# The norm of y moved inside a scan chunk on ScalarE, and the waits of the scan put in another order

## The chip, the cores and the metric

The kernel runs on the 8 cores of one Trainium2 chip, cores 0 to 3 on one die and 4 to 7 on the other. Each core computes one of the 8 batch elements by itself. The metric is the device time of the slowest core in microseconds; the profile shown is of the slowest core of one execution (core 4).

## The reference, cut to what matters

One backbone layer: a modulated norm, one input projection, a Fourier mix of one group of channels beside a two-directional state-space scan of the others, one output projection, then a SwiGLU FFN. The change is in the scan of the latent tokens, whose mathematics per chunk of 128 tokens is this:

```python
seg = a_cs[:, :, :, None] - a_cs[:, :, None]
decay = jnp.exp(jnp.where(lower, seg, -jnp.inf))
scores = jnp.einsum('bcqgn,bcsgn->bcqsg', Cq, Bq)
y_diag = jnp.einsum('bcqsg,bcqsgr,bcsgrp->bcqgrp', scores, decay, xq)
y_off = jnp.einsum('bcqgn,bcgrpn,bcqgr->bcqgrp', Cq, h_in, jnp.exp(a_cs))
...
h = jnp.exp(a_c)[..., None, None] * h + s_c      # from chunk to chunk
...
y = rms_norm(y * jax.nn.silu(z), g_ssd)          # y of both directions and the skip
return jnp.concatenate([fourier_mix(u_f), y], axis=-1) @ w_out
```

There are 12 heads in 4 groups of 3, a state of 128, and 768 channels of y.

## The kernel before, in words

The program is written engine by engine: each engine's order is the order of the code, and engines meet through semaphores only. `x.inc(...)` signals an event, `wait_ge(*x.at(...))` waits for it. After the input projection, the Fourier part and the backward pass over all chunk states (`dve_bwd`), the forward scan goes over chunks `cc` = 2 to 17 (0 and 1 are the context). It is here that both directions' outputs are made. Each chunk has four groups `g`. The text calls the vector engine's product of group `g` w(g).

What a chunk does, by engine:

- TensorE (`pe_scan`): exponents of group g for both directions (`pe_expo`, L983 and L984, twice), the scores (`pe_scores`), the off-diagonal products of the forward and the backward state (`pe_off`, L1010), the chunk's state (`pe_state_fwd`, L1020), the diagonal products y (`pe_y`, L1033 to L1035), and the transposes of an older chunk's normed y (`pe_ytr`, L1045).
- ScalarE (`act_scan`): the exponential of each exponent pair (`act_expo`, L1347, two instructions), hin, the bf16 copy of the forward state (`act_hin`, L1369), the norm's scaling of y (`act_yn`, L1353), the copy of the transposed norm out of PSUM (`act_ynT`, L1357), and the squares for the norm (`act_ysq`, L1363).
- Vector engine (`dve_scan`): w(g), decay times scores (`dve_w`, L1685), the off-diagonal parts scaled (`dve_off`, L1699), y summed (`dve_y`, L1709, L1710), the state adds (`dve_hfwd`, L1663), and in the last chunk the scaling of w_out (L1742).
- GpSimd (`pool_scan`): the state times its decay (`pool_hmul`, L501), x times its weights for the next chunk (`pool_xw`, L489), the rstd of y of chunk cc - 2 (`pool_rstdy`, L507, L510), the offset sum of the two off-diagonal parts (L539), and y times z of chunk cc - 1 (`pool_yz`, L515). In chunk 14 it also issues the load of w_out (L531).

So a chunk's y passes through several chunks: made in chunk cc, summed, times z and squared in cc + 1, rstd, normed and transposed in cc + 2. Buffers tie the stages: exps and products have three slots, `yn` one. PSUM banks 6 and 7 (`ST0`) hold in turn the off-diagonal products, the state and the transposed norm, so `pe_off` of the next chunk waits for `ynT`. The Block of all engines has no other order. A first chunk with a norm is cc = 4.

Of the kernel before, what the change touches and what calls it, by code (L numbers as in the profile page):

```python
# [19 lines left out]
NCH = 18  # L20
# [54 lines left out]
def bc_mid(ap2, n):  # L75
    P, Fd = ap2.shape
    return ap2.rearrange("p (o f) -> p o f", o=1).to_broadcast([P, n, Fd])
# [7 lines left out]
def flat(t):  # L85
    return t.rearrange("p a b -> p (a b)")
# [13 lines left out]
def build(counts):  # L100
# [26 lines left out]
    with ExitStack() as st:  # L127
# [3 lines left out]
        def signal(name):  # L131
            return Signal(st.enter_context(nc.semaphore(name)), counts.setdefault(name, {}))
# [4 lines left out]
        def PB(i):  # L137
            return banks[i][:, :]

        def PBH(i):  # L140
            return banks[i][:, :].bitcast(BF16)
# [202 lines left out]
        stp = signal("pe_state")  # L344
        hmul = signal("dve_hdecay")
        hmul_p = signal("pool_hdecay")
        hst = signal("dve_state")
        hin = signal("act_hin")
        sco = signal("pe_scores")
        xpo = signal("pe_exponents")  # L350
        eex = signal("act_decay")
        wmu = signal("dve_weights")
        ymm = signal("pe_y")
        off_ps = signal("pe_off")
        off_v = signal("dve_off")
        off_s = signal("pool_offsum")
# [639 lines left out]
        def pe_off(pe, cc, d):  # L996

            t0 = (cc - 2) * 128
            if d == 0:
                pe.wait_ge(*hin.at(cc, 0))  # L1000
                pe.wait_ge(*hst.at(cc - 1, 0, 1))
                if cc > 4:
                    pe.wait_ge(*ynT.at(cc - 3))
            hsrc = hF_bf if d == 0 else hinB[:, cc - 2, :]
            for half in range(2):
                if d == 1:
                    pe.wait_ge(*off_v.at(cc, 0, half))
                for q in range(2):
                    g = 2 * half + q
                    ins = pe.matmul(PB(ST0 + half)[:, q * 192:(q + 1) * 192], lhsT=xbcBC[:, 4 + g, t0:t0 + 128],  # L1010
                                    rhs=hsrc[:, g * 192:(g + 1) * 192], start=True, stop=True)
                ins.then_inc(*off_ps.inc(cc, d, half))
# [24 lines left out]

        def pe_ytr(pe, cc):
            pe.wait_ge(*nrm.at("yn", cc))
            if cc + 3 < NCH:  # L1040
                pe.wait_ge(*hst.at(cc + 2, 0, 0))
            elif cc + 3 == NCH:
                pe.wait_ge(*off_v.at(cc + 2, 1, 0))
            for j in range(6):
                ins = pe.transpose(out=PBH(ST0)[:, j * 128:(j + 1) * 128], in_=yn[:, j * 128:(j + 1) * 128], identity=ident)  # L1045
            ins.then_inc(*ytr.inc(cc))

        def pe_scan(pe):
# [3 lines left out]
            pe_expo(pe, 2, 0)  # L1052
            pe_dense(pe, SC[1], 8)
            pe_off(pe, 2, 0)
            for cc in range(2, NCH):
                pe_expo(pe, cc, 1)
                if cc > 2:
                    pe_y(pe, cc - 1, 3)
                else:
                    pe_dense(pe, SC[1], 6)  # L1060
                pe_off(pe, cc, 1)
                pe_expo(pe, cc, 2)
                if cc + 1 < NCH:
                    pe_state_fwd(pe, cc)
                pe_expo(pe, cc, 3)
                if cc + 1 < NCH:
                    pe_scores(pe, cc + 1)
                pe_y(pe, cc, 0)
                if cc >= 4:
                    pe_ytr(pe, cc - 2)  # L1070
                if cc + 1 < NCH:
                    pe_expo(pe, cc + 1, 0)
                pe_y(pe, cc, 1)
                if cc + 1 < NCH:
                    pe_off(pe, cc + 1, 0)
                pe_y(pe, cc, 2)
            pe_y(pe, NCH - 1, 3)
            pe.wait_ge(*ynT.at(NCH - 3))
            pe_ytr(pe, NCH - 2)

        def pe_out(pe, i):
# [254 lines left out]
        def act_btok(act, n):  # L1336
            cc = order_b[n]
            act.wait_ge(*btr.at(cc))
            act.activation(out=B_tok[:, cc, :], in_=PBH(n % 2)[:, 0:512], func=AF.Identity).then_inc(*btk.inc(cc))

        def act_expo(act, cc, g):
            n = 4 * cc + g
            for d in range(2):
                act.wait_ge(*xpo.at(cc, g, d))
                if n >= 11:
                    act.wait_ge(*wmu.at((n - 3) // 4, (n - 3) % 4))
                act.activation(out=flat(E_s[n % 3][:, 3 * d:3 * d + 3, :]), in_=PB(EX[d])[:, 0:384], func=AF.Exp).then_inc(*eex.inc(cc, g, d))  # L1347

        def act_yn(act, cc):
            act.wait_ge(*ry.at(cc))  # L1350
            if cc > 2:
                act.wait_ge(*ytr.at(cc - 1))
            act.activation(out=yn, in_=yvs[cc % 2], func=AF.Copy, scale=rstdy[:, cc - 2:cc - 1]).then_inc(*nrm.inc("yn", cc))  # L1353

        def act_ynT(act, cc):
            act.wait_ge(*ytr.at(cc))
            act.activation(out=hinB[:, cc - 2, :], in_=PBH(ST0)[:, 0:768], func=AF.Identity).then_inc(*ynT.inc(cc))  # L1357

        def act_ysq(act, cc):
            act.wait_ge(*yz.at(cc))  # L1360
            if cc > 2:
                act.wait_ge(*nrm.at("sq", cc - 1))
            act.activation(out=junky, in_=yvs[cc % 2], func=AF.Square, accum_out=ssqy[:, cc - 2:cc - 1]).then_inc(*nrm.inc("sq", cc))  # L1363

        def act_hin(act, cc):
            act.wait_ge(*hst.at(cc - 1, 0, 1))
            if cc > 2:
                act.wait_ge(*off_ps.at(cc - 1, 0, 1))
            act.activation(out=hF_bf, in_=hF[(cc - 1) % 2], func=AF.Identity).then_inc(*hin.inc(cc, 0))  # L1369

        def act_scan(act):
            act_btok(act, 0)
            act_btok(act, 1)
            for n, cc in enumerate(order_b):
                if n + 2 < NCH:
                    act_btok(act, n + 2)
                if cc >= 2:
                    act.wait_ge(*hst.at(order_b[n - 1], 1, 1))
                    act.activation(out=hinB[:, cc - 2, :], in_=hB[(n - 1) % 2], func=AF.Identity).then_inc(*hin.inc(cc, 1))
            act_hin(act, 2)  # L1380
            act_expo(act, 2, 0)
            for cc in range(2, NCH):
                for g in range(1, 4):
                    act_expo(act, cc, g)
                if cc >= 4:
                    act_yn(act, cc - 2)
                if cc + 1 < NCH:
                    act_hin(act, cc + 1)
                if cc >= 4:
                    act_ynT(act, cc - 2)  # L1390
                if cc + 1 < NCH:
                    act_expo(act, cc + 1, 0)
                if cc > 2:
                    act_ysq(act, cc - 1)
            act_yn(act, NCH - 2)
            act_ynT(act, NCH - 2)
            act_ysq(act, NCH - 1)
# [261 lines left out]
        def dve_hadd(dve, cc, d, hs, b0):  # L1659

            for half in range(2):
                part = slice(half * 384, (half + 1) * 384)
                dve.tensor_tensor(out=hs[:, part], in0=PB(b0 + half)[:, 0:384], in1=tmpS[:, part], op=ALU.add).then_inc(*hst.inc(cc, d, half))  # L1663
# [14 lines left out]
        def dve_w(dve, cc, g):  # L1678

            n = 4 * cc + g  # L1680
            dve.wait_ge(*sco.at(cc))
            dve.wait_ge(*eex.at(cc, g, 1))
            if n >= 11:
                dve.wait_ge(*ymm.at((n - 3) // 4, (n - 3) % 4))
            dve.tensor_tensor(out=W_s[n % 3], in0=E_s[n % 3], in1=bc_mid(PB(SC[cc % 2])[:, g * 128:(g + 1) * 128], 6),  # L1685
                              op=ALU.mult).then_inc(*wmu.inc(cc, g))

# [13 lines left out]
                                  in1=bc_last(ea[:, cc, h0_:h0_ + 6], 64), op=ALU.mult).then_inc(*off_v.inc(cc, d, half))  # L1701

        def dve_y(dve, cc):
            dve.wait_ge(*ymm.at(cc, 3))
            dve.wait_ge(*off_s.at(cc))
            if cc >= 4:
                dve.wait_ge(*nrm.at("yn", cc - 2))
            y, t = yvs[cc % 2], t1[cc % 2]
            dve.tensor_tensor(out=y[:, 0:512], in0=PB(Y0), in1=t[:, 0:512], op=ALU.add)  # L1709
            dve.tensor_tensor(out=y[:, 512:768], in0=PB(Y1)[:, 0:256], in1=t[:, 512:768], op=ALU.add).then_inc(*yva.inc(cc))  # L1710

        def dve_hfwd(dve, cc):
            dve.wait_ge(*stp.at(cc, 0))
            dve.wait_ge(*hmul_p.at(cc))
            if cc > 2:
                dve.wait_ge(*hin.at(cc - 1, 0))
            dve_hadd(dve, cc, 0, hF[cc % 2], ST0)

        def dve_scan(dve):
# [216 lines left out]
```

## Time and profile before

| | us |
|---|---|
| median of 3 runs | 1143.17 |
| lowest and highest | 1140.79, 1147.16 |
| the profiled execution | 1144.08 |
| its span, core 4 | 1142.5 |
| spans of the other cores | 1127.5 to 1142.3 |

Busy in the profiled span: TensorE 979.0 us (86%), vector engine 500.8 (44%), ScalarE 399.1 (35%), GpSimd 325.8 (29%). The profiled execution's own time is the span and 1.58 us around it. These shares are means over very different stages. Most of TensorE's time lies in the FFN behind the scan. The forward scan runs from about 455 to 597 us; a change in it is read there, and what it saves or costs moves all that follows.

### The profile page before, as it was taken

The page shows a single profiled execution, that of the slowest core. Times are in us where ns is not written, and L with a number is a line of the kernel's source. Part 1 is how long each engine was busy: PE and PEld are TensorE (multiplying, and loading weights), DVE is VectorE, ACT ScalarE, POOL GpSimd, SP SyncE. Part 2 cuts the span into 40 slices and gives each one's busy share as a digit, 9 for nine tenths or more (in the row PEclk, how much of TensorE's full clock was granted, in tenths as well). Part 3 has the DMA queues.
Part 4 walks back from the last instruction along what each step waited for, and adds up shares of the span by engine and source line. Part 5 has one row for each costly group of instructions (what it writes and reads, how often), then busy time and mean ns, then how long its engine had stood idle before and what let it go on. Part 6 is the DMA issues. An engine that isn't in the chain of part 4 may idle for free.

```text
span 1142.5 us, 18341 instructions; the slowest of 8 cores (1127.5 to 1142.5 us)
## 1 busy us (share of the span) xinstructions
PE 979.0 (86%) x5885; PEld 502.4 (44%) x5885; DVE 500.8 (44%) x856; ACT 399.1 (35%) x763; POOL 325.8 (29%) x424
## 2 busy tenths in 40 slices
PE   1188999998899556777779889999999999999997
PEld 1153455444455433454444444444443444444443
DVE  3243312774664387888877761211101251211034
ACT  2254123442343444677766651111101121111021
POOL 5111100001010076787856641112021311222101
PEclk9599999998899756999989999999998999999999
DMA  9937543534671000000417346665453886877412
GB/s 204 196 89 158 42 107 61 56 44 67 93 94 51 16 9 1 3 3 4 76 39 166 111 75 78 81 81 72 63 79 56 120 188 89 111 111 102 57 46 111
DMA packets 102355, 91.74 MB, mean 80 GB/s; under 512 B 21592, under 2 KB 91672, under 8 KB 102136
## 3 DMA queue, kind: packets, MB, share of 16 engines
q0 software_dynamic: 90240, 55.63, 37.6%
q1 hardware_dynamic: 12024, 34.93, 9.6%
q8 instruction: 53, 0.87, 0.3%
q14 instruction: 38, 0.31, 0.1%
HBM read 137.39 MB, written 8.78 MB: 128 GB/s over the span
## 4 chain that ended last, share of the span: by engine, by line
PE 66%; DVE 10%; DMA 9%; issue 7%; ACT 5%; POOL 2%; DVEq 1%; ACTq 0%; POOLq 0%; SPq 0%
PE ps L1138 13%; PE ps L1145 13%; PE ps L1184 10%; PE ps L800 9%; PE ps L826 4%; DMA arena<-w_ada 4%; DMA arena<-w_in 4%; PE ps L786 4%; PE ps L1200 3%; DVE arena L1663 2%; DVE arena L1670 2%; DVE arena L1699 1%; DVE arena L1757 1%; PE ps L877 1%; ACT arena L1353 1%
## 5 line engine op out<-in xcount | busy, mean ns | idle before, releaser
L1138 PE MATMUL ps<-arena 128*128 128x512 bf16 x704 | 166.3, 379 | 1.0 <-DVE arena L1792 1.0
L1145 PE MATMUL ps<-arena 128*128 128x512 bf16 x704 | 166.3, 379 | 0.0
L800 PE MATMUL ps<-arena 128*128 128x512 bf16 (+3 forms) x664 | 145.9, 371 | 14.6 <-DMA arena<-w_in 11.1
L1813 DVE TENSOR_TENSOR arena<-arena,ps 128x512 bf16<-128x512 bf16 x88 | 60.5, 687 | 223.0 <-PE ps L1145 223.0
L1446 ACT ACTIVATE arena<-ps 128x512 bf16<-128x512 f32 x88 | 52.6, 597 | 239.0 <-PE ps L1138 239.0
L1184 PE MATMUL ps<-arena 128*128 128x512 bf16 x528 | 119.0, 385 | 3.7 <-DVE arena L1829 2.7
L1138 PEld LDWEIGHTS ps<-arena 128*128 128x128 bf16 x704 | 68.6, 98 | 83.6 <-issue 1.5
L1145 PEld LDWEIGHTS ps<-arena 128*128 128x128 bf16 x704 | 68.9, 98 | 83.1
L800 PEld LDWEIGHTS ps<-arena 128*128 128x128 bf16 (+1 forms) x664 | 65.3, 100 | 83.7 <-issue 21.9
L1184 PEld LDWEIGHTS ps<-arena 128*128 128x128 bf16 x528 | 52.2, 99 | 70.2 <-issue 11.0
L1555 DVE SCALAR_TENSOR_TENSOR arena<-arena 128x512 f32<-128x512 bf16 x102 | 76.6, 751 | 11.0 <-DVE arena L1555 0.5
L578 POOL DMA_DIRECT2D arena<-w_gate x22 | 19.6, 892 | 196.2 <-PE ps L1145 184.3
L826 PE MATMUL ps<-arena 128*128 128x512 bf16 x273 | 68.6, 392 | 6.0 <-DVE arena L1584 6.0
L1435 ACT ACTIVATE arena<-ps 128x512 bf16<-128x512 f32 x32 | 19.1, 596 | 146.5 <-PE ps L1184 115.8
L1347 ACT ACTIVATE arena<-ps 128x384 bf16<-128x384 f32 x128 | 56.1, 492 | 33.0 <-PE ps L984 32.8
L1685 DVE TENSOR_TENSOR arena<-arena,ps 128x768 bf16<-128x768 bf16 x64 | 57.8, 946 | 14.4 <-PE ps L1035 12.6
L587 POOL DMA_DIRECT2D arena<-w_down x33 | 23.3, 715 | 123.3 <-PE ps L1184 123.3
L1096 PE MATMUL ps<-arena 128*128 128x512 bf16 x256 | 58.3, 382 | 0.0
L489 POOL TENSOR_TENSOR arena<-arena 128x768 bf16<-128x768 bf16 x35 | 53.5, 1532 | 12.0 <-PE ps L948 12.0
L1270 ACT ACTIVATE arena<-ps,arena 128x512 bf16<-128x512 f32 (+1 forms) x53 | 33.3, 631 | 54.8 <-PE ps L826 47.7
L483 POOL DMA_DIRECT2D arena<-w_ada x8 | 7.0, 878 | 148.1 <-PE ps L731 58.4
L1246 ACT ACTIVATE arena<-ps 128x512 bf16<-128x512 f32 x44 | 26.5, 603 | 55.1 <-PE ps L800 54.0
(190 smaller groups left out, 1487.5 us busy)
## 6 DMA issues: line engine op xcount, KB each, us to landing
arena<-x SPq DMA_DIRECT2D x32, 512.0 KB, 5.1
arena<-w_ada POOLq DMA_DIRECT2D x12, 1024.0 KB, 11.9
arena<-w_gate POOLq DMA_DIRECT2D x22, 512.0 KB, 5.8
arena<-w_up POOLq DMA_DIRECT2D x22, 512.0 KB, 7.7
arena<-w_down POOLq DMA_DIRECT2D x44, 256.0 KB, 5.0
out<-arena SPq DMA_DIRECT2D x16, 512.0 KB, 2.9
arena<-w_in POOLq DMA_DIRECT2D x16, 256.0 KB, 9.1
arena<-dftc SPq DMA_DIRECT2D x8, 256.0 KB, 5.9
```

Source lines behind the costliest of these rows:

```text
L489: pool.tensor_tensor(out=heads(xw[slot]), in0=heads(x_tok[:, cc, :]), in1=bc_last(wstt[:, cc, 12 * d:12 * d + 12], 64), op=ALU.mult).then_ ...
L800: ins = pe.matmul(PB(pa)[0:wc, 0:ntok], lhsT=w[:, k, 0:wc], rhs=rhs, start=(k == 0), stop=(k == 7))
L826: ins = pe.matmul(PB(pbb).rearrange("p (r w) -> p r w", r=8), lhsT=dg[pos[c] % 3][:, k, :], rhs=padl[n % 2][:, :, k:k + 64], start=(k == 0 ...
L1096: ins = pe.matmul(PB(ob[nh]), lhsT=lt, rhs=w[:, k, nh * 512:(nh + 1) * 512], start=(k == 0), stop=(k == 7))
L1138: ins = pe.matmul(PB(gb), lhsT=wgs[n % 2][:, k, fi * 128:(fi + 1) * 128], rhs=h2T[:, k, tok0:tok0 + 512], start=(k == 0), stop=(k == 7))
L1145: ins = pe.matmul(PB(ub), lhsT=wus[n % 2][:, k, fi * 128:(fi + 1) * 128], rhs=h2T[:, k, tok0:tok0 + 512], start=(k == 0), stop=(k == 7))
L1184: ins = pe.matmul(PB(t), lhsT=hT[:, fc, t * 128:(t + 1) * 128], rhs=wds[n % 4][:, fc % 2, :], start=(fc == 0), stop=(fc == NFC - 1))
L1347: act.activation(out=flat(E_s[n % 3][:, 3 * d:3 * d + 3, :]), in_=PB(EX[d])[:, 0:384], func=AF.Exp).then_inc(*eex.inc(cc, g, d))
L1446: act.activation(out=sg[tg], in_=PB(0 if tg == 0 else 2), func=AF.Silu).then_inc(*sgl.inc(hh, fc, tg))
L1555: dve.scalar_tensor_tensor(out=acc, in0=pad[:, :, j:j + 64], scalar=w[:, j:j + 1], in1=acc, op0=ALU.mult, op1=ALU.add).then_inc(*tap.inc(n ...
L1685: dve.tensor_tensor(out=W_s[n % 3], in0=E_s[n % 3], in1=bc_mid(PB(SC[cc % 2])[:, g * 128:(g + 1) * 128], 6), op=ALU.mult).then_inc(*wmu.in ...
L1813: dve.tensor_tensor(out=hT[:, fc, tg * 512:(tg + 1) * 512], in0=sg[tg], in1=PB(1 if tg == 0 else 3), op=ALU.mult).then_inc(*hid.inc(hh, fc ...
```

## The change

On ScalarE the norm's scaling (`act_yn`) moves from behind the fourth exp pair to between the pair of group 1 and that of group 2 in each chunk from 4 on. Ahead of several instructions the waits stand in another order: the wait for the exp, the matmul or the state last. `act_expo` waits once for its slot rather than once for each direction, `dve_w` waits for the scores in group 0 alone, and `pe_off` no longer waits for the state add, whose result it reads through hin. The two branches in `pe_ytr` are written in another order and mean the same.

```diff
@@ pe_off
                 pe.wait_ge(*hin.at(cc, 0))
-                pe.wait_ge(*hst.at(cc - 1, 0, 1))
                 if cc > 4:
@@ act_expo
             n = 4 * cc + g
+            if n >= 11:
+                act.wait_ge(*wmu.at((n - 3) // 4, (n - 3) % 4))
             for d in range(2):
                 act.wait_ge(*xpo.at(cc, g, d))
-                if n >= 11:
-                    act.wait_ge(*wmu.at((n - 3) // 4, (n - 3) % 4))
@@ act_hin
-            act.wait_ge(*hst.at(cc - 1, 0, 1))
             if cc > 2:
                 act.wait_ge(*off_ps.at(cc - 1, 0, 1))
+            act.wait_ge(*hst.at(cc - 1, 0, 1))
@@ act_scan
-                for g in range(1, 4):
-                    act_expo(act, cc, g)
+                act_expo(act, cc, 1)
                 if cc >= 4:
                     act_yn(act, cc - 2)
+                act_expo(act, cc, 2)
+                act_expo(act, cc, 3)
                 if cc + 1 < NCH:
                     act_hin(act, cc + 1)
@@ dve_w
-            dve.wait_ge(*sco.at(cc))
-            dve.wait_ge(*eex.at(cc, g, 1))
+            if g == 0:
+                dve.wait_ge(*sco.at(cc))
             if n >= 11:
                 dve.wait_ge(*ymm.at((n - 3) // 4, (n - 3) % 4))
+            dve.wait_ge(*eex.at(cc, g, 1))
@@ dve_y
-            dve.wait_ge(*ymm.at(cc, 3))
-            dve.wait_ge(*off_s.at(cc))
             if cc >= 4:
                 dve.wait_ge(*nrm.at("yn", cc - 2))
+            dve.wait_ge(*off_s.at(cc))
+            dve.wait_ge(*ymm.at(cc, 3))
@@ dve_hfwd
-            dve.wait_ge(*stp.at(cc, 0))
-            dve.wait_ge(*hmul_p.at(cc))
             if cc > 2:
                 dve.wait_ge(*hin.at(cc - 1, 0))
+            dve.wait_ge(*hmul_p.at(cc))
+            dve.wait_ge(*stp.at(cc, 0))
```

ScalarE in a middle chunk before, from the squares of one chunk to hin's successor; in brackets are the semaphores waited for, in the order of the waits (pe_exponents is the matmul pair of the exponents, dve_weights the slot set free by w, pool_rstdy the rstd, dve_state the state adds):

```order
L1363 ACTIVATE arena<-arena 128x768 [waits pool_yz,act_norm]
L1347 ACTIVATE arena<-ps 128x384 [waits pe_exponents,dve_weights] x6
L1353 ACTIVATE arena<-arena 128x768 [waits pool_rstdy,pe_ytr]
L1369 ACTIVATE arena<-arena 128x768 [waits dve_state,pe_off]
L1357 ACTIVATE arena<-ps 128x768 [waits pe_ytr]
```

The same place in the changed kernel (its lines are one lower):

```order
L1362 ACTIVATE arena<-arena 128x768 [waits pool_yz,act_norm]
L1346 ACTIVATE arena<-ps 128x384 [waits dve_weights,pe_exponents]
L1346 ACTIVATE arena<-ps 128x384 [waits pe_exponents]
L1352 ACTIVATE arena<-arena 128x768 [waits pool_rstdy,pe_ytr]
L1346 ACTIVATE arena<-ps 128x384 [waits dve_weights,pe_exponents]
L1346 ACTIVATE arena<-ps 128x384 [waits pe_exponents]
L1346 ACTIVATE arena<-ps 128x384 [waits dve_weights,pe_exponents]
L1346 ACTIVATE arena<-ps 128x384 [waits pe_exponents]
L1368 ACTIVATE arena<-arena 128x768 [waits pe_off,dve_state]
L1356 ACTIVATE arena<-ps 128x768 [waits pe_ytr]
```

The norm, with its wait for the rstd, now stands ahead of two exp pairs, and hin follows the last pair at once.

The vector engine in a middle chunk before, from y of the chunk before to the four products (the last three of this chunk and the first of the next; pe_y is the diagonal matmuls, act_decay the exp, pe_state the chunk's state):

```order
L1709 TENSOR_TENSOR arena<-ps,arena 128x512 [waits pe_y,pool_offsum,act_norm]
L1710 TENSOR_TENSOR arena<-ps,arena 128x256
L1663 TENSOR_TENSOR arena<-ps,arena 128x384 [waits pe_state,pool_hdecay,act_hin]
L1663 TENSOR_TENSOR arena<-ps,arena 128x384
L1685 TENSOR_TENSOR arena<-arena,ps 128x768 [waits pe_scores,act_decay,pe_y] x4
```

The same place in the changed kernel:

```order
L1710 TENSOR_TENSOR arena<-ps,arena 128x512 [waits act_norm,pool_offsum,pe_y]
L1711 TENSOR_TENSOR arena<-ps,arena 128x256
L1663 TENSOR_TENSOR arena<-ps,arena 128x384 [waits act_hin,pool_hdecay,pe_state]
L1663 TENSOR_TENSOR arena<-ps,arena 128x384
L1686 TENSOR_TENSOR arena<-arena,ps 128x768 [waits pe_y,act_decay] x3
L1686 TENSOR_TENSOR arena<-arena,ps 128x768 [waits pe_scores,pe_y,act_decay]
```

No instruction of the vector engine moves; the order of its waits does, and three of four products lose the wait for the scores.

## Rows read from the trace of the kernel before

**Rows 1.** Timeline, vector engine: start, length, line, count, in brackets idle and releaser

```profile
479.31 0.95 DVE L1685 TENSOR_TENSOR arena<-arena,ps 128x768 bf16<-128x768 bf16 x1 [0.93 <-PE ps L1035]
...
513.16 0.95 DVE L1685 TENSOR_TENSOR arena<-arena,ps 128x768 bf16<-128x768 bf16 x1 [0.93 <-PE ps L1035]
...
517.03 1.01 DVE L1663 TENSOR_TENSOR arena<-ps,arena 128x384 f32<-128x384 f32 x2
...
521.56 0.95 DVE L1685 TENSOR_TENSOR arena<-arena,ps 128x768 bf16<-128x768 bf16 x1 [0.93 <-PE ps L1035]
...
580.89 0.95 DVE L1685 TENSOR_TENSOR arena<-arena,ps 128x768 bf16<-128x768 bf16 x1 [0.92 <-PE ps L1035]
```

**Rows 2.** Timeline, GpSimd in chunks 3 and 4

```profile
466.70 1.82 POOL L539 TENSOR_TENSOR arena<-arena 128x768 f32<-128x768 f32 x1 [2.51 <-DVE arena L1699]
...
471.51 1.47 POOL L489 TENSOR_TENSOR arena<-arena 128x768 bf16<-128x768 bf16 x1
...
473.41 0.57 POOL L510 TENSOR_TENSOR arena<-arena 128x1 f32<-128x1 f32 x1
474.08 1.82 POOL L539 TENSOR_TENSOR arena<-arena 128x768 f32<-128x768 f32 x1
```

**Rows 3.** Stretches: length, busy (count) of PE, PEld, DVE, ACT, POOL, clock, DMA

```profile
480.00:580.00 100.00, 72.87 (x869) 48.96 (x865) 87.65 (x144) 76.04 (x153) 81.26 (x71) 1.00 0.14 24
590.00:600.00 10.00, 9.53 (x57) 5.01 (x58) 4.05 (x9) 5.12 (x10) 5.62 (x8) 0.81 0.05 7
```

**Rows 4.** Timeline, ScalarE in the middle of the scan

```profile
516.00 0.87 ACT L1347 ACTIVATE arena<-ps 128x384 bf16<-128x384 f32 x2 [1.43 <-PE ps L984]
...
517.27 0.87 ACT L1347 ACTIVATE arena<-ps 128x384 bf16<-128x384 f32 x2 [0.40 <-PE ps L984]
...
518.04 0.93 ACT L1353 ACTIVATE arena<-arena 128x768 bf16<-128x768 f32 x1
...
518.86 0.83 ACT L1369 ACTIVATE arena<-arena 128x768 bf16<-128x768 f32 x1
...
519.81 0.81 ACT L1357 ACTIVATE arena<-ps 128x768 bf16<-128x768 bf16 x1
...
520.52 0.87 ACT L1347 ACTIVATE arena<-ps 128x384 bf16<-128x384 f32 x2
```

**Rows 5.** Timeline, TensorE in the same chunk

```profile
516.79 0.32 PE L984 MATMUL ps<-arena 128*128 128x384 bf16 x1
...
519.22 0.49 PE L1045 MATMUL ps<-arena 128*128 128x128 bf16 x6 [1.23 <-ACT arena L1353]
```

**Rows 6.** Timeline, chunk 2, all engines

```profile
454.24 0.85 ACT L1347 ACTIVATE arena<-ps 128x384 bf16<-128x384 f32 x2
...
455.19 0.95 DVE L1685 TENSOR_TENSOR arena<-arena,ps 128x768 bf16<-128x768 bf16 x1 [1.80 <-ACT arena L1347]
...
456.13 0.33 PE L984 MATMUL ps<-arena 128*128 128x384 bf16 x1
...
456.55 0.87 ACT L1347 ACTIVATE arena<-ps 128x384 bf16<-128x384 f32 x2 [1.47 <-PE ps L984]
```

**Rows 7.** Timeline, GpSimd in the middle of the scan and in chunk 14

```profile
516.33 1.82 POOL L539 TENSOR_TENSOR arena<-arena 128x768 f32<-128x768 f32 x1 [1.15 <-DVE arena L1699]
...
523.04 0.55 POOL L510 TENSOR_TENSOR arena<-arena 128x1 f32<-128x1 f32 x1
...
553.85 0.98 POOL L531 DMA_DIRECT2D arena<-w_out  x1
```

**Rows 8.** Timeline, the norm released by the rstd behind the last chunk

```profile
589.97 0.55 POOL L510 TENSOR_TENSOR arena<-arena 128x1 f32<-128x1 f32 x1
...
590.67 0.94 ACT L1353 ACTIVATE arena<-arena 128x768 bf16<-128x768 f32 x1 [1.19 <-POOL arena L510]
```

**Rows 9.** Timeline, vector engine, the scaling of w_out in chunk 17

```profile
584.76 3.56 DVE L1742 TENSOR_SCALAR arena<-arena 128x1024 bf16<-128x1024 bf16 x3
...
590.84 1.26 DVE L1742 TENSOR_SCALAR arena<-arena 128x1024 bf16<-128x1024 bf16 x3
```

More of the change, by code:

```diff
@@ L1039, in pe_ytr @@
             pe.wait_ge(*nrm.at("yn", cc))
-            if cc + 3 < NCH:
+            if cc + 3 == NCH:
+                pe.wait_ge(*off_v.at(cc + 2, 1, 0))
+            elif cc + 3 < NCH:
                 pe.wait_ge(*hst.at(cc + 2, 0, 0))
-            elif cc + 3 == NCH:
-                pe.wait_ge(*off_v.at(cc + 2, 1, 0))
             for j in range(6):
```

## The prediction

> **What bounds the kernel now.** I read the vector engine's timeline over the forward scan first. In a chunk, `dve_scan` runs w(0), four products on the off-diagonal part, y of the chunk before, the two state adds, and w(1) to w(3). In that timeline they follow each other without idle, and then comes a hole of 0.93 us before the next w(0), in brackets in [rows 1]: w(0) starts at 513.16 and again at 521.56, 8.40 apart. From chunk 5's w(0) at 479.31 to chunk 17's at 580.89 there are 12 such periods in 101.58 us, that is 8.39 each and 0.90 over. The hole isn't vector work. The hole is absent before chunk 4, where no norm of y has run yet, and [rows 2] shows that period from GpSimd's side: its offset sum (L539) starts at 466.70 and again at 474.08, 7.38 apart, the second time without idle. The stretch view [rows 3] says the same: in 100 us of scan the vector engine is busy 87.65, GpSimd 81.26, ScalarE 76.04, TensorE 72.87. No engine is full, so a chain sets the period.
>
> The chain is read from ScalarE's timeline [rows 4], counted from w(0) at 513.16. Second exp pair at +2.84 (TensorE's exponents release it, behind the products); 1.27 to the third pair, through TensorE; 0.77 to the norm of y (L1353); 0.82 to hin (L1369); 0.95 to the copy of the transposed norm (L1357), which waits for TensorE's transposes, themselves released by the norm [rows 5]; 0.71 to the next chunk's first exp pair; 1.04 from there to w(0). Sum: 2.84 + 1.27 + 0.77 + 0.82 + 0.95 + 0.71 + 1.04 = 8.40. The hole is this chain, and the norm is in it twice: its own 0.82, and the transposes that follow it (0.95 where hin alone would take 0.83 less an overlap of 0.10, so 0.73).
>
> **The change, part by part.** *The norm moved.* ScalarE idles 1.43 us between the first and the second exp pair (in brackets at 516.00, [rows 4]), so the norm's 0.93 could lie there. After the move hin follows the third pair directly, and the transposes run while hin does. Without another wait: second pair 2.84, third +1.27, hin +0.77, copy +0.73, exp +0.71, w(0) +1.04 = 7.36.
>
> *The waits.* Each wait is an instruction of its own, and one that stands behind the wait that comes last is paid after it. From a matmul's start (L984) to its exp: 0.42 in chunk 2, which waits for the exponents alone (456.13 to 456.55, [rows 6]); 0.48 where a second wait follows (516.79 to 517.27, [rows 4, 5]). So 0.06. From the exp pair's end to w(0): 0.10 in chunk 2 (455.09 to 455.19, [rows 6]) against 0.17 (520.52 + 0.87 = 521.39 to 521.56, [rows 1, 4]). So 0.07. On the chain that is 0.06 before the second pair, 0.06 before the third, 0.07 before w(0). But hin also needs the state adds: they end at 4.88 (517.03 + 1.01 = 518.04), plus 0.10 as for w(0). So hin starts at 4.98, not at 2.78 + 1.21 + 0.77 = 4.76, and the chunk becomes 4.98 + 0.73 + 0.71 + 0.97 = 7.39, the same as the vector engine's and GpSimd's own 7.38. TensorE's dropped wait on the state is hidden: the transposed copy ends later than the state (518.04 against 520.62). The first two state adds of the scan now have a passed wait behind GpSimd's product, +0.07 twice, and the later ones of chunk 2 and the last y gain as much; I cost these at nothing. Were one such wait uncovered in each of the 16 chunks it would be 0.07 x 16 = 1.1.
>
> *What is late next.* The norm waits for GpSimd's rstd (L507, L510), and GpSimd gets there through the offset sum, z product, state product and x product. In the chunk shown, L539 starts at 516.33, 3.17 after w(0), and L510 ends at 523.04 + 0.55 = 523.59 [rows 7], 7.26 later. Today rstd is ready 2.03 after w(0) (523.59 - 521.56) and nothing waits for it; in a chunk 7.39 long it is ready 3.04 after, when the second exp pair could already have started. Moved in front of that pair, the norm holds it. This makes a chain over two chunks: 3.17 + 7.26, then 0.15 to the norm (590.52 to 590.67, [rows 8]), 0.82, 1.22 to the third pair (1.27 less 0.06, rounded up), 0.77, 0.73, 0.71, 0.97 = 15.80 for two chunks. A chunk of 7.39 is therefore followed by one of 8.41, mean 7.90, instead of 8.39.
>
> *Sum.* Chunk 4 is the first with a norm: L510 ends at 473.41 + 0.57 = 473.98 [rows 2]; plus 0.10 (no second wait here), 0.82, 1.22, 0.77, 0.73, 0.71, 0.97 gives chunk 5's w(0) at 479.30, where it is now: no gain. From chunk 5 to 13 there are four pairs, 63.2. In chunk 14 GpSimd also issues the w_out load, 0.98 us (553.85, [rows 7]), inside the two-chunk chain: 16.8 for the pair to chunk 15. From chunk 16 on GpSimd has no x product (L489, 1.47 in [rows 2]), so rstd is early and the last two chunks take 2 x 7.39 = 14.8. Of the 0.90 of irregular time I keep 0.6, since part of it lies where the new chain has slack. New: 63.2 + 16.8 + 14.8 + 0.6 = 95.4 against 101.58, -6.2.
>
> Behind the scan everything shifts with it; the w_out load, issued at 553.85 [rows 7] and first used at 584.76 [rows 9], keeps some 29 us of these 31. One cost: TensorE's granted clock is 1.00 through the scan and 0.81 in the ten us at its end [rows 3], where TensorE had been waiting behind the vector engine's scaling of w_out. Today most of that half-clock stretch lies under this wait; it may now reach further over the output projection's matmuls, which are back to back (9.53 of 10 us busy). A mean of 0.81 over 10 us is 3.8 us at half rate, which can cost matmuls at most 1.9. Bounds: no change if the stretch moves with the work, up to 1.9 more if today it costs nothing and then falls on matmuls. I take 0.4, near the lower, as the same idle time causes it. Sum: -6.2 + 0.4 = -5.8 on 1144.08 (span 1142.5 and 1.58 around it) = 1138.3; the median of the runs is 0.9 lower, so 1137.4.
>
> The Trainium skill ("TensorE: Matmul & The Clock Gate", Part 1) says that activity releases the throttle and idling brings it back; by that rule the low stretch goes with the idle time and the 0.4 would be 0. The trace agrees as far as the clock falls only at the scan's end, where TensorE idled.
>
> **The rivals.** *All three tie (0.12).* If rstd comes earlier than I compose it, every chunk takes 7.39. For: chunks 3 and 4 do. Against: GpSimd's 7.26 is continuous work. Gain: 12 x 1.00 + 0.3, with the w_out issue's 1.0 off, some -11 to -12: 1131 to 1132.
>
> *The norm only swaps places (0.14).* Its wait for rstd holds the second pair in each chunk as in chunk 4 (gain nothing there). That needs rstd at 3.1 after every w(0), one chunk's chain instead of two. Time 1142 to 1144.
>
> *The half clock lands badly (0.10).* Gain 6.2 less 1.9 gives 1138.9; a stretch half as long again (2.9) gives 1139.9, and together with more irregular delays 1141. For: TensorE starts its projection right there. Against: the idle time that brings the low stretch moves along.
>
> *Slower (0.06): the vector engine blocks GpSimd.* With less idle, its instructions could hold GpSimd's up. A vector TENSOR_SCALAR on w_out takes 1.19 us beside GpSimd's work (3.56 for three) and 0.42 alone (1.26 for three) [rows 9], so the two can exclude each other. The two-chunk chain holds 7.26 of GpSimd; it turns to a loss once that grows by 16.79 - 15.80 = 1.0, i.e. 14%. At 30% (2.2): 18.0 per pair, 9.0 a chunk, 12 x 0.6 = +7: 1150. Against: L539 takes 1.82 both where the vector engine never idles and where it does [rows 2, 7], and the scan's vector work reads one operand from PSUM.
>
> The Trainium skill ("SBUF — State Buffer", Who interferes with whom) gives the port pair of the two as an exclusive lock, taken by a vector operation with two SBUF inputs against GpSimd's reads, or in a 2-port mode. By it w_out's scaling collides and the scan's products don't; the rows agree.
>
> **How the numbers follow.** Forecast 0.58, rivals 0.12, 0.14, 0.10, 0.06. A measurement of this kernel tells 0.5% (5.7 us) from no change. The forecast's own range is 1135 to 1140, and 1137.4 is just at that limit, so its weight splits nearly evenly: 0.31 faster, 0.27 same. Faster 0.31 + 0.12 + a share for runs with fewer irregular delays than I kept = 0.48; same 0.45; slower 0.07. The range for 8 in 10 reaches down to the tie of all three and up past the half-clock case, and leaves out most of the swap and the slower one: 1131 to 1142.
>
> **What would show it.** The distances between w(0) alternate, 7.4 and 8.4; the short chunks have no idle before w(0), the long about 0.9; the norm on ScalarE is released by L510 in the long chunks and starts 2.9 to 3.2 after w(0); chunk 5 starts no earlier than now; chunk 13 to 15 takes 16.8; exp to w(0) is 0.10. It is wrong if the periods are all alike, at 7.4 or 8.4, if L539 grows beyond 1.82, or if the granted clock falls inside the scan.

## The result and the profile after

The changed kernel takes 1136.45 us (median of 20 runs), the kernel before 1142.37 (median of 20 beside them). The ratio is 0.9952, interval 0.9931 to 0.9972: 5.5 us less, between 3.2 and 7.9. It is not the quotient of the two medians, since executions in which a whole die ran slower at a lower granted clock (1 of the 20 of the changed kernel) are left out of it. Averaged over all 8 cores of the executions that count, the span falls from 1133.6 (15 of the kernel before, taken beside the experiments) to 1127.0 (19), by 6.6. The profiled execution took 1135.69 us, its slowest core's span is 1134.15 against 1142.45.

In the profile the scan itself can be told apart from all else. From w(0) of chunk 2 to the first vector product of the output projection core 4 takes 136.43 us, before 143.80: 7.37 less. Of the 8.3 between the two spans 2.0 are from ahead of the scan (w(0) of chunk 2 at 453.21 against 455.19), and 1.0 is lost behind it (544.5 against 543.5 us); both lie within what the cores of one execution differ by there (541.8 to 545.1 us behind the scan before, 541.9 to 544.5 after). The mean over the cores behind the scan is 542.7 before and 542.8 after.

The vector engine's timeline of the changed kernel, each chunk's w(0) from chunk 5 on (those of chunks 16 and 17 start without idle and are the last of the four products in the last two rows, at 564.45 and 571.83):

```profile
477.17 0.95 DVE L1686 TENSOR_TENSOR arena<-arena,ps 128x768 bf16<-128x768 bf16 x1 [0.89 <-ACT arena L1346]
484.86 0.95 DVE L1686 TENSOR_TENSOR arena<-arena,ps 128x768 bf16<-128x768 bf16 x1 [0.21 <-ACT arena L1346]
492.95 0.95 DVE L1686 TENSOR_TENSOR arena<-arena,ps 128x768 bf16<-128x768 bf16 x1 [0.62 <-ACT arena L1346]
500.63 0.95 DVE L1686 TENSOR_TENSOR arena<-arena,ps 128x768 bf16<-128x768 bf16 x1 [0.21 <-ACT arena L1346]
508.73 0.95 DVE L1686 TENSOR_TENSOR arena<-arena,ps 128x768 bf16<-128x768 bf16 x1 [0.63 <-ACT arena L1346]
516.68 0.96 DVE L1686 TENSOR_TENSOR arena<-arena,ps 128x768 bf16<-128x768 bf16 x1 [0.47 <-ACT arena L1346]
524.50 0.95 DVE L1686 TENSOR_TENSOR arena<-arena,ps 128x768 bf16<-128x768 bf16 x1 [0.35 <-ACT arena L1346]
532.45 0.95 DVE L1686 TENSOR_TENSOR arena<-arena,ps 128x768 bf16<-128x768 bf16 x1 [0.47 <-ACT arena L1346]
540.28 0.95 DVE L1686 TENSOR_TENSOR arena<-arena,ps 128x768 bf16<-128x768 bf16 x1 [0.36 <-ACT arena L1346]
548.49 0.95 DVE L1686 TENSOR_TENSOR arena<-arena,ps 128x768 bf16<-128x768 bf16 x1 [0.74 <-ACT arena L1346]
557.06 0.95 DVE L1686 TENSOR_TENSOR arena<-arena,ps 128x768 bf16<-128x768 bf16 x1 [1.09 <-ACT arena L1346]
...
561.86 3.54 DVE L1686 TENSOR_TENSOR arena<-arena,ps 128x768 bf16<-128x768 bf16 x4
...
569.24 3.54 DVE L1686 TENSOR_TENSOR arena<-arena,ps 128x768 bf16<-128x768 bf16 x4
```

The distances are 7.69, 8.09, 7.68, 8.10, 7.95, 7.82, 7.95, 7.83, 8.21, 8.57, 7.39, 7.38. Taken alone they look irregular. Taken two apart they don't: from chunk 5 to 7 to 9 to 11 to 13 they are 15.78, 15.78, 15.77, 15.78; then 16.78 to chunk 15, and 14.77 to 17. The idle before w(0), always 0.93 in [rows 1], goes with the distance. The profile now names ScalarE's exp as its releaser, where [rows 1] has TensorE's L1035. With the waits alone in the new order (below) it names the exp too, so the name goes with which wait stands last, and not with the move. On all 8 cores the first four sums over two chunks are 15.77 to 15.79.

ScalarE's timeline of the changed kernel over two of these chunks, w(0) at 500.63 and 508.73:

```profile
503.52 0.94 ACT L1352 ACTIVATE arena<-arena 128x768 bf16<-128x768 f32 x1 [1.41 <-POOL arena L510]
504.37 0.85 ACT L1346 ACTIVATE arena<-ps 128x384 bf16<-128x384 f32 x2
505.56 0.87 ACT L1346 ACTIVATE arena<-ps 128x384 bf16<-128x384 f32 x2 [0.34 <-PE ps L984]
506.33 0.83 ACT L1368 ACTIVATE arena<-arena 128x768 bf16<-128x768 f32 x1
507.06 0.80 ACT L1356 ACTIVATE arena<-ps 128x768 bf16<-128x768 bf16 x1
507.76 0.87 ACT L1346 ACTIVATE arena<-ps 128x384 bf16<-128x384 f32 x2
...
511.19 0.94 ACT L1352 ACTIVATE arena<-arena 128x768 bf16<-128x768 f32 x1 [0.98 <-POOL arena L510]
```

Against [rows 4]: the norm (L1352) now stands ahead of the second pair and starts 2.89 and 2.46 after w(0), both times released by GpSimd's L510. From the norm the chain runs 0.85, 1.19, 0.77, 0.73, 0.70 to the next exp pair, and 0.97 to w(0) at 508.73: 5.21. The transposed copy (L1356) follows hin at 0.73 instead of 0.95, for the transposes are done by then.

GpSimd in the same stretch:

```profile
502.83 0.55 POOL L510 TENSOR_TENSOR arena<-arena 128x1 f32<-128x1 f32 x1
503.80 1.81 POOL L539 TENSOR_TENSOR arena<-arena 128x768 f32<-128x768 f32 x1 [0.42 <-DVE arena L1700]
```

L510 ends at 503.38 and the norm starts 0.14 later [rows 8]; L539 takes 1.81, as in [rows 7]. Its idle before L539 is 0.42 here against 1.15. Two stretches of the changed kernel, the columns as in [rows 3]:

```profile
480.00:570.00 90.00, 69.52 (x847) 46.59 (x844) 83.58 (x138) 72.80 (x149) 79.09 (x68) 1.00 0.16 26
581.00:591.00 10.00, 9.36 (x55) 4.86 (x57) 4.24 (x8) 5.33 (x11) 5.28 (x8) 0.78 0.08 5
```

The vector engine is busy 92.9% of the scan (83.58 of 90) against 87.65%. The granted clock is 1.00 through the scan on all 8 cores and 0.78 on core 4 in ten microseconds that begin 8.6 ahead of the projection's first vector product (589.64); in [rows 3] it is 0.81 in ten that begin 9.0 ahead of it.

### The profile page after: what moved, and what is told of

It reads as the page before. It is cut to its first block, busy times and chain, and to the rows that moved or that the text cites. A ratio compares the mean times of both kernels' runs of the same rounds, so it can differ in the third digit from the quotient of the medians.

```text
span 1134.2 us, 18137 instructions; the slowest of 8 cores (1120.4 to 1134.2 us)
## 1 busy us (share of the span) xinstructions
PE 967.0 (85%) x5806; PEld 497.3 (44%) x5885; DVE 500.7 (44%) x856; ACT 398.4 (35%) x763; POOL 324.6 (29%) x424
## 4 chain that ended last, share of the span: by engine, by line
PE 62%; DMA 11%; DVE 10%; issue 7%; ACT 4%; POOL 3%; DVEq 1%; ACTq 0%; POOLq 0%; SPq 0%
PE ps L1137 13%; PE ps L1144 13%; PE ps L1183 10%; PE ps L800 8%; DMA arena<-w_in 6%; DMA arena<-w_ada 4%; PE ps L826 4%; PE ps L786 4%; PE ps L1199 3%; DVE arena L1663 2%; DVE arena L1670 2%; DVE arena L1758 1%; ACT arena L1346 1%; DVE arena L1700 1%; PE ps L877 1%
## 5 line engine op out<-in xcount | busy, mean ns | idle before, releaser
L800 PE MATMUL ps<-arena 128*128 128x512 bf16 (+2 forms) x647 | 142.4, 368 | 20.1 <-DMA arena<-w_in 15.5
L1446 ACT ACTIVATE arena<-ps 128x512 bf16<-128x512 f32 x88 | 52.6, 597 | 239.0 <-PE ps L1137 239.0
L1435 ACT ACTIVATE arena<-ps 128x512 bf16<-128x512 f32 x32 | 19.1, 596 | 145.9 <-PE ps L1183 115.2
L983 PE MATMUL ps<-arena 128*128 128x384 bf16 x128 | 41.5, 325 | 8.1 <-ACT arena L1346 8.1
```

Source lines behind the costliest of these rows:

```text
L800: ins = pe.matmul(PB(pa)[0:wc, 0:ntok], lhsT=w[:, k, 0:wc], rhs=rhs, start=(k == 0), stop=(k == 7))
L1446: act.activation(out=sg[tg], in_=PB(0 if tg == 0 else 2), func=AF.Silu).then_inc(*sgl.inc(hh, fc, tg))
```

## The experiments

Scans are compared by the time from w(0) of chunk 5 to w(0) of chunk 17, called the twelve chunks below: before 101.57 to 101.60 on all 8 cores, after 94.63 to 94.69. It tells a tenth of a microsecond where whole runs tell some. The numbers are of all 8 cores of each profile. The last three kernels ran only once or twice and are judged by this time alone.

**One part alone: the move.** The waits stand as before.

```diff
-                for g in range(1, 4):
-                    act_expo(act, cc, g)
+                act_expo(act, cc, 1)
                 if cc >= 4:
                     act_yn(act, cc - 2)
+                act_expo(act, cc, 2)
+                act_expo(act, cc, 3)
```

> The norm is moved, all waits stand as before the change. Theory (a chain over two chunks through GpSimd's rstd sets the period): two chunks take 15.80 plus 0.06 for the second wait before the third exp pair and 0.07 for the waits behind the exp at w(0), 15.93; from w(0) of chunk 5 to w(0) of chunk 17 about 95.7 us, where the whole change has 94.7 and before 101.6. So the move alone brings some 6 of the 7. Rival (the order of the waits does the larger part): about 99 to 101.

Measured: 95.8 to 96.1 on five cores and 96.7 to 96.8 on three. The three owe it to TensorE's clock in the chunk of the w_out load, which takes 10.2 to 10.4 there instead of 9.4 to 9.5. The norm waits longest in this chunk, 2.66 us. ScalarE's timeline of core 4, then that of core 1, whose granted clock stayed at 1.00:

```profile
542.76 0.94 ACT L1353 ACTIVATE arena<-arena 128x768 bf16<-128x768 f32 x1 [2.66 <-POOL arena L510]
543.60 0.85 ACT L1347 ACTIVATE arena<-ps 128x384 bf16<-128x384 f32 x2
545.16 1.13 ACT L1347 ACTIVATE arena<-ps 128x384 bf16<-128x384 f32 x2 [0.71 <-PE ps L984]
```

```profile
554.85 0.94 ACT L1353 ACTIVATE arena<-arena 128x768 bf16<-128x768 f32 x1 [2.66 <-POOL arena L510]
555.69 0.85 ACT L1347 ACTIVATE arena<-ps 128x384 bf16<-128x384 f32 x2
556.94 0.87 ACT L1347 ACTIVATE arena<-ps 128x384 bf16<-128x384 f32 x2 [0.40 <-PE ps L984]
```

From the second to the third pair core 4 needs 1.56, core 1 1.25, and the stretch view of core 4 has the clock (columns as in [rows 3]):

```profile
480.00:540.00 60.00, 46.09 (x577) 31.45 (x575) 55.20 (x89) 48.97 (x101) 52.85 (x45) 1.00 0.03 4
540.00:550.00 10.00, 7.49 (x74) 5.12 (x74) 7.24 (x13) 6.21 (x14) 8.75 (x9) 0.83 1.08 196
```

0.83 over ten microseconds is 3.4 at 1.2 GHz. On all 8 cores TensorE idles 2.0 us in this chunk; on five the clock then falls, between 0.2 us before the end of the idle time and 1.4 after it. On three of the five the low stretch falls on this chunk's chain and costs 1.0, on two it starts later and costs 0.1. The first pairs from chunk 5 on core 1 are 7.69 + 8.21 and 7.69 + 8.20, so 15.90 and 15.89 where 15.93 was expected. The third, from chunk 9 to 11, takes 16.24 to 16.26 on all cores, since w(0) of chunk 11 starts 1.40 behind the exp instead of 1.05; the fourth is 15.90 again. Whole runs: 1136.8 us, ratio 0.9952 (0.9934 to 0.9971). The move brings 5.5 to 5.8 of the 6.9 on the five cores at 95.8 to 96.1, and 4.8 on the three others.

**The other part alone: the waits.** The changed kernel with the norm back in its place, behind the fourth pair.

```diff
-                act_expo(act, cc, 1)
+                for g in range(1, 4):
+                    act_expo(act, cc, g)
                 if cc >= 4:
                     act_yn(act, cc - 2)
-                act_expo(act, cc, 2)
-                act_expo(act, cc, 3)
```

> The waits in the new order, the norm where it was. Theory: the chain of before loses 0.06 before the second exp pair, 0.06 before the third and 0.07 before w(0): 8.40 becomes 8.21 a chunk, all alike; w(0) of chunk 5 to w(0) of chunk 17 takes 12 x 8.21 + 0.9 = 99.4, that is 2.2 less than before. Rival (passed waits are hidden behind running work): 8.39 a chunk, 101.6.

Measured: 98.75 to 98.87 on seven cores, 100.0 on one; the distances on the seven are 8.21 to 8.23, with four of 8.25 to 8.27. The 8.21 is as expected, but the 0.9 of irregular time is 0.2 here, so the twelve chunks take 0.6 less than the 99.4 expected. On the eighth core the copy of the transposed norm often starts later behind hin (1.10 instead of 0.95 in one chunk); why stays open. Ratio 0.9984 (0.9965 to 1.0002), which whole runs can't tell from none. So the satisfied waits behind the last one cost what was read for them in [rows 4, 6]. Two further savings show here and in the changed kernel, and not with the move alone: the distance from chunk 2 to 3 takes 8.21 instead of 8.35, and from w(0) of chunk 17 to the projection's first product 17.8 instead of 18.1. These 0.14 and 0.29 are the waits' as well. The two parts don't add: 5.7 and 2.8 alone, 6.9 together. The chain over two chunks passes the third pair and w(0) only once in two chunks and not the wait ahead of the second pair, so the waits are worth 0.12 in a pair there (15.90 against 15.78), where they are worth 0.36 in two chunks here (16.79 against 16.43).

**The suspected cause taken away: rstd earlier.** The changed kernel, and GpSimd makes the rstd ahead of the x product.

```diff
                 if cc + 1 < NCH:
                     pool_hmul(pool, cc)
-                    if cc + 2 < NCH:
-                        pool_xw(pool, cc + 1, 0, (cc + 1) % 2)
                 if cc >= 4:
                     pool_rstdy(pool, cc - 2)
+                if cc + 2 < NCH:
+                    pool_xw(pool, cc + 1, 0, (cc + 1) % 2)
```

> The changed kernel, and GpSimd makes the rstd right after the state product, ahead of the x product, so about 1.4 us earlier in the chunk. Theory (the norm's wait for the rstd is what makes the chain of two chunks): that chain falls to 14.4, under twice 7.39, and the period becomes what the vector engine, GpSimd and ScalarE's chain tie at, 7.39; w(0) of chunk 5 to w(0) of chunk 17 in 88.7 + 0.9 for the w_out issue + up to 0.9 irregular = 89 to 90.5, and ScalarE's wait for L510 is near zero: some 4 to 5 us faster than the changed kernel, 11 faster than before. Rival (something else holds the chunk at 7.9): 94.7 as in the changed kernel.

Measured: 89.40 to 89.46 on all cores, the distances 7.38 to 7.45 save near the w_out load (7.5 and 7.96). Whole runs: 1128.04 us, ratio 0.9879 (0.9861 to 0.9896), 13.8 us under the kernel before. The vector engine's timeline has the products of two chunks in one row again, since nothing idles between them:

```profile
517.98 3.54 DVE L1686 TENSOR_TENSOR arena<-arena,ps 128x768 bf16<-128x768 bf16 x4
...
525.36 3.54 DVE L1686 TENSOR_TENSOR arena<-arena,ps 128x768 bf16<-128x768 bf16 x4
```

The expectation's second half missed: ScalarE still waits for L510, 5.6 us in 80. Its timeline shows why that costs nothing:

```profile
522.48 0.94 ACT L1352 ACTIVATE arena<-arena 128x768 bf16<-128x768 f32 x1 [0.43 <-POOL arena L510]
523.38 0.87 ACT L1346 ACTIVATE arena<-ps 128x384 bf16<-128x384 f32 x2
524.59 0.87 ACT L1346 ACTIVATE arena<-ps 128x384 bf16<-128x384 f32 x2 [0.34 <-PE ps L984]
525.54 0.84 ACT L1368 ACTIVATE arena<-arena 128x768 bf16<-128x768 f32 x1
```

w(0) starts at 520.57 here (the last 0.95 of the row at 517.98, which ends at 521.52). The norm waits, but in time in which ScalarE would have waited for TensorE's exponents; hin (525.54) starts 0.95 behind the third pair rather than 0.77, held by the state add, as the prediction's 4.98 has it.

**Another place: the norm between the second and the third pair.**

```diff
                 act_expo(act, cc, 1)
+                act_expo(act, cc, 2)
                 if cc >= 4:
                     act_yn(act, cc - 2)
-                act_expo(act, cc, 2)
                 act_expo(act, cc, 3)
```

> The changed kernel with the norm between the second and the third exp pair instead. Theory: the rstd (2.9 after w(0)) is there when the second pair ends, so the norm waits for nothing, but its 0.82 stands in the chain within the chunk: 2.78 + 0.77 + 0.82 + 0.77 + 0.73 + 0.71 + 0.97 = 7.55 a chunk, all alike; w(0) of chunk 5 to w(0) of chunk 17 in 12 x 7.55 + up to 1 = 90.6 to 91.6, some 3 to 4 us under the changed kernel. Rival (the place between the first two pairs is better, as ScalarE idles there): above 94.7.

Measured: 90.85 to 91.02, the distances 7.52 to 7.57, save 8.02 to 8.05 at the w_out load and 7.62 or 7.63 behind it on three cores. Whole runs: 1129.59 us, ratio 0.9892 (0.9871 to 0.9914). ScalarE's timeline:

```profile
524.63 0.88 ACT L1346 ACTIVATE arena<-ps 128x384 bf16<-128x384 f32 x2 [1.30 <-PE ps L984]
525.39 0.94 ACT L1352 ACTIVATE arena<-arena 128x768 bf16<-128x768 f32 x1
526.22 0.87 ACT L1346 ACTIVATE arena<-ps 128x384 bf16<-128x384 f32 x2
526.96 0.86 ACT L1368 ACTIVATE arena<-arena 128x768 bf16<-128x768 f32 x1
```

The norm has no idle before it. It costs its 0.83 within a chunk, but hides the third pair's trip through TensorE behind itself. The idle place the change chose (1.30 before the second pair) stays empty, and yet this kernel is ahead by 3.7 us in the twelve chunks.

**The suspected chain lengthened.** The changed kernel, with the small mean operation ahead of the rstd's power done twice more.

```diff
             pool.wait_ge(*ry.at("mean", cc))
+            for k in range(2):
+                pool.tensor_scalar(out=rstdy[:, l:l + 1], in0=ssqy[:, l:l + 1], scalar1=1.0 / 768, scalar2=EPS, op0=ALU.mult,
+                                   op1=ALU.add).then_inc(*ry.inc("again", k, cc))
+                pool.wait_ge(*ry.at("again", k, cc))
```

> The changed kernel, and GpSimd repeats the small mean operation of the rstd twice, each waiting for the one before, 0.34 each (0.68 a chunk). Theory (the rstd lies on a chain over two chunks): each pair of chunks grows by 0.68, from 15.78 to 16.46; w(0) of chunk 5 to w(0) of chunk 13 takes 65.8 instead of 63.1, and to chunk 17 about 98. Rival (GpSimd's load or a chain over one chunk sets the period): each chunk grows by 0.68, 68.5 to chunk 13.

Measured: from chunk 5 to 13 65.83 to 65.9 us; the first pairs are 8.08 + 8.37 on five cores and 8.24 + 8.23 on three, and all pairs of these eight chunks 16.45 to 16.48. How a pair is split differs from core to core, its sum does not: two chains lie interleaved, one through the odd chunks and one through the even, each with its own start. The twelve chunks take 99.0 to 99.1, one more than expected, as the last two chunks stay at 7.9 and 7.8.

```profile
518.63 0.95 DVE L1690 TENSOR_TENSOR arena<-arena,ps 128x768 bf16<-128x768 bf16 x1 [1.03 <-ACT arena L1350]
...
526.61 0.95 DVE L1690 TENSOR_TENSOR arena<-arena,ps 128x768 bf16<-128x768 bf16 x1 [0.51 <-ACT arena L1350]
...
535.10 0.95 DVE L1690 TENSOR_TENSOR arena<-arena,ps 128x768 bf16<-128x768 bf16 x1 [1.03 <-ACT arena L1350]
```

518.63 to 535.10, three w(0) of core 1, is 16.47.

The two groups of cores part in chunk 4, which takes 10.0 us on the five and 9.0 on the three. On all eight the norm waits 2.75 to 2.77 us there and TensorE idles 1.8; on the five the granted clock then falls for 3.4 us. Core 4, one of the five, and core 1, one of the three:

```profile
467.00:477.00 10.00, 7.07 (x68) 4.54 (x65) 8.38 (x14) 6.10 (x12) 9.46 (x11) 0.83 0.01 3
```

```profile
467.00:477.00 10.00, 6.65 (x88) 4.46 (x85) 8.58 (x14) 6.90 (x16) 9.46 (x11) 1.00 0.01 3
```

From the norm to w(0) of chunk 5 it takes 6.1 to 6.2 on the five and 5.2 on the three. It is the same kernel with the same wait, so this 1.0 is the price of the lower clock.

**The rstd behind the offset sum.**

```diff
-                if cc >= 4:
-                    pool_rstdy(pool, cc - 2)
                 pool.wait_ge(*off_v.at(cc, 1, 1))
                 pool.tensor_tensor(out=t1[cc % 2], in0=t1[cc % 2], in1=t2, op=ALU.add).then_inc(*off_s.inc(cc))
+                if cc >= 4:
+                    pool_rstdy(pool, cc - 2)
```

> The changed kernel, and GpSimd makes the rstd behind the offset sum of the chunk instead of ahead of it. Theory: the chain then closes within one chunk: 3.17 to the offset sum, 1.78 for it, 0.34 + 0.55 for the rstd, 0.15 to the norm, 5.22 from the norm to the next w(0) = 11.2 a chunk, all alike; w(0) of chunk 5 to w(0) of chunk 17 about 134.5, so some 35 us slower than the kernel before. Rival (the norm's wait costs only what ScalarE idles anyway): 95 to 100.

Measured: 12.0 to 12.5 a chunk, mostly 12.5, the twelve chunks 149.1 to 150.0, the slowest core's span 1197.2 us. The mechanism is the one expected and its size is 1.3 a chunk short. One chunk of core 7, w(0) at 546.88, in ScalarE's timeline:

```profile
552.98 0.93 ACT L1352 ACTIVATE arena<-arena 128x768 bf16<-128x768 f32 x1 [4.62 <-POOL arena L510]
553.82 0.85 ACT L1346 ACTIVATE arena<-ps 128x384 bf16<-128x384 f32 x2
555.33 0.49 ACT L1346 ACTIVATE arena<-ps 128x384 bf16<-128x384 f32 x1 [0.66 <-PE ps L984]
555.97 0.49 ACT L1346 ACTIVATE arena<-ps 128x384 bf16<-128x384 f32 x1
556.35 0.83 ACT L1368 ACTIVATE arena<-arena 128x768 bf16<-128x768 f32 x1
557.51 0.81 ACT L1356 ACTIVATE arena<-ps 128x768 bf16<-128x768 bf16 x1 [0.33 <-PE ps L1044]
558.22 1.06 ACT L1346 ACTIVATE arena<-ps 128x384 bf16<-128x384 f32 x2
```

and the stretches of the same core:

```profile
480.00:580.00 100.00, 64.52 (x593) 43.96 (x592) 60.17 (x97) 53.79 (x104) 56.02 (x49) 0.77 0.01 2
```

From the norm to the second pair 0.84, to the third 1.51 (1.19 in the changed kernel), to hin 1.02 (0.77), to the copy 1.16 (0.73), to the exp 0.71, to w(0) at 559.39 1.17 (0.97). The four excesses, 0.32 + 0.25 + 0.43 + 0.20 = 1.20, all stand behind work of TensorE or reach over it, and its granted clock is 0.77 in this scan, which idles it for 4.0 us in each chunk. The clock is 1.00 over 480 to 560 us in all other kernels, save on five cores of the one with the move alone. With the lengthened rstd above, the low clock of chunk 4 adds nearly the same to the first three of these steps (0.31, 0.26 and 0.42 on core 4 against core 1) and nothing to the last. In the one chunk of core 5 in which the clock falls only after the third pair, this pair starts after 1.20 again, and the chunk takes 11.98. The Trainium skill's rule ("TensorE: Matmul & The Clock Gate", Part 1), that idling brings the throttle back, agrees with that.

**The dropped wait put back.** The changed kernel, with TensorE waiting for the state add again.

```diff
                 pe.wait_ge(*hin.at(cc, 0))
+                pe.wait_ge(*hst.at(cc - 1, 0, 1))
```

> The changed kernel with TensorE's wait for the state add put back ahead of the forward off-diagonal matmuls. Theory (hidden, since the wait for the transposed copy behind it comes last): w(0) of chunk 5 to w(0) of chunk 17 stays at 94.7. Rival (each wait passed costs TensorE time): 0.07 a chunk, 95.5.

Measured: 94.63 to 94.70, the same as without it.

## Why the prediction was right

The forecast was 1137.4, and 5.8 less than before; measured were 1136.45 and 5.5 less (3.2 to 7.9). By its own steps:

- *The chain before* is confirmed: the waits alone take off 0.19 a chunk, to the 8.21 that it gives.
- *The one-chunk limit of 7.39*: the kernel with the early rstd runs at 7.38 to 7.45, and so do the last two chunks of the changed kernel (7.39, 7.38).
- *The two-chunk chain of 15.80*: measured 15.77 to 15.79; 16.46 with 0.68 added to GpSimd's part, and gone with the rstd moved up. Its GpSimd part is as read: on core 4 L539 starts 3.16 to 3.19 after w(0) in every chunk, and L510 ends 7.24 or 7.25 later from chunk 4 to 12.
- *Chunk 4 gains nothing*: it takes 8.36 against 8.38. *Chunk 13 to 15 at 16.8*: 16.78. *The last two at 14.8*: 14.77.
- *The irregular time, kept as 0.6*: mis-sized, it is 0.0 in the sum. Four pairs at 15.80 would be 63.2, and 63.11 were measured without any extra. Before, chunks 5, 10 and 12 are longer than the others by 0.28, 0.36 and 0.23, each at another step: ahead of the second exp pair, between the exp and w(0), and between the third pair and the norm. In the changed kernel the second pair always follows the norm at 0.84 or little more, and w(0) the exp at 0.97 or 0.98. It has three delays of 0.28 instead, all between the third pair and hin, in chunks 5, 9 and 13: chunk 5 takes 7.69 instead of 7.39, and the even chain takes 16.05 from chunk 8 to 10 and 16.04 from 12 to 14. They hit the chain of the even chunks, and the end is set by the odd one, which also has the w_out load and so has the even one wait for it at chunk 15 and 16. The prediction's reason, that part of the time falls where the new chain has slack, thus holds for these three. That nothing at all fell on the odd chain is luck: with the move alone one delay of 0.35 does, and with the waits alone, where no second chain can hide anything, only 0.2 is left. What makes these delays stays open.
- *A plain alternation of 7.4 and 8.4*: the sums are right, the split isn't. A delay in one chain shifts it against the other for good, so it was 7.7 and 8.1.
- *The waits outside the twelve chunks at nothing*: they brought 0.14 in chunk 2 and 0.29 at the scan's end.
- *The half clock at 0.4*: 0 as far as the profiles tell. The low stretch lasts 6.8 us on every core in both kernels, starts 10.2 to 12.0 ahead of the projection's first vector product before and 9.5 to 11.3 after, and what lies behind the scan takes 542.7 and 542.8 in the mean of the cores.

With these, the scan's own change is 7.4 (6.9 in the twelve chunks, 0.4 outside) where 6.2 was forecast. That the forecast of 5.8 came within 0.3 of the runs' 5.5 is luck: the interval of the runs is 4.7 wide and holds 7.4 too. The mechanism was right, and three small terms, 0.6 of irregular time, 0.4 of clock and 0.4 of waits, were left on the cautious side.

Of the rivals, the tie of all three engines is what the early rstd makes true, not the change. That the norm only swaps places holds for chunk 4 alone. GpSimd was not held up: L539 takes 1.81 with the vector engine 93% busy.

## What to carry to other kernels

An idle place in an engine's order is worth only what its new occupant's input allows: before moving an instruction forward, add up when its input is ready in the new, shorter period, along the whole path over as many rounds as it takes. A period that alternates or wanders while its sums over two rounds are constant tells of a chain over two rounds; the cure is in the producer's order (here 1.5 us on GpSimd, worth 5.2 more), or a place one step later. A wait instruction already satisfied cost 0.06 to 0.07 us here where it stood behind the one that comes last on the path, and nothing at the one other place that was tried (TensorE's wait for the state add, ahead of a later one).

## What the runs showed that was not expected

- Delays in one of two interleaved chains don't show at the end if the other ends last: three of 0.28 us in the changed kernel cost nothing (7.69 for 7.39, and 16.05 for 15.78 over two). This alone does not explain why the 0.9 us of irregular time is missing from the sum, since it lay at other steps before, and only 0.2 shows with the waits alone, where there is one chain.
- TensorE left waiting for 4 us in each chunk ran the scan at a granted clock of 0.77, and this added 1.2 us to each chunk of 11.3: a chain that is too long makes itself longer. One norm held for 2.66 us, with TensorE idle for 2.0, brought 3.4 us at 1.2 GHz on five of eight cores and cost 1.0 us on three; with the lengthened rstd a hold of 2.76 and 1.8 idle did so on five, at 1.0 us each.
- The changed kernel stays clear of it: its longest hold of the norm in the scan is 2.1 us, at chunk 4, TensorE idles no longer than 1.3 us at a time on any core, and the granted clock is 1.00 on all 8 cores from chunk 2 to w(0) of chunk 17.
